# A hybrid encoder layer: the norm's statistics as a step of their own, the skip product behind the decay weighting, three half units at the dt place

**Profile.** How to read it: one execution, slowest core, us unless ns; L and a number is a source line. 1 busy time by engine, 2 the same in 40 slices (tenths; PEclk the granted TensorE clock), 3 DMA queues, 4 the chain that set the end, 5 groups by cost and what they waited for, 6 DMA issues and landing times.

```text
span 1757.4 us, 31882 instructions; the slowest of 8 cores (1751.9 to 1757.4 us)
## 1 busy us (share of the span) xinstructions
PE 1571.3 (89%) x10898; PEld 961.8 (55%) x11048; DVE 953.7 (54%) x1506; ACT 595.4 (34%) x937; POOL 484.9 (28%) x519
## 2 busy tenths in 40 slices
PE   3776789899998999999998999899999999887993
PEld 2443545577446754576446754566446754565463
DVE  2557246574656646575637546574638546573113
ACT  2434313333333343344234343334234333333101
POOL 1221032012910164013701082014600181014504
PEclk9868889999999999999999999999999999998997
DMA  9999978723564265624554244524562355322532
GB/s 192 188 156 171 124 173 192 173 67 124 182 175 117 70 192 156 174 67 145 180 189 98 99 169 157 159 92 140 173 203 74 109 165 168 105 96 90 169 122 81
DMA packets 68374, 249.41 MB, mean 142 GB/s; under 512 B 8310, under 2 KB 8566, under 8 KB 67484
## 3 DMA queue, kind: packets, MB, share of 16 engines
q1 hardware_dynamic: 54368, 193.71, 35.1%
q0 software_dynamic: 13552, 53.11, 16.9%
q10 hardware_dynamic: 300, 0.55, 0.1%
HBM read 257.49 MB, written 39.87 MB: 169 GB/s over the span
## 4 chain that ended last, share of the span: by engine, by line
PE 78%; DVE 8%; issue 6%; DMA 3%; ACT 3%; POOL 1%; DVEq 0%; ACTq 0%; POOLq 0%; SPq 0%
PE bank L854 34%; PE bank L886 14%; PE bank L683 9%; PE bank L824 7%; PE bank L670 3%; DMA sb_slot<-wscr 2%; DVE sb_l_st L1102 2%; PE bank L739 1%; DVE sb_hb L1303 1%; DMA sb_hT<-x 1%; PE bank L649 1%; PE bank L743 1%; DVE sb_F L1167 1%; PE bank L833 1%; PE bank L754 1%
## 5 line engine op out<-in xcount | busy, mean ns | idle before, releaser
L854 PE MATMUL bank<-sb_hT,sb_slot 128*128 128x512 bf16 x2756 | 606.1, 379 | 5.5 <-DVE sb_hT L1310 1.4
L854 PEld LDWEIGHTS bank<-sb_hT,sb_slot 128*128 128x128 bf16 x2816 | 274.7, 98 | 332.2 <-issue 3.0
L886 PE MATMUL bank<-sb_slot,sb_act 128*128 128x256 bf16 x2816 | 337.0, 275 | 6.9 <-DVE sb_act L1330 3.3
L886 PEld LDWEIGHTS bank<-sb_slot,sb_act 128*128 128x128 bf16 x2816 | 274.4, 99 | 53.6 <-issue 12.4
L1330 DVE TENSOR_TENSOR sb_act<-sb_sgf,bank 128x512 bf16<-128x512 f32 x176 | 118.6, 684 | 279.9 <-PE bank L854 271.0
L1068 ACT ACTIVATE sb_sgf<-bank 128x512 f32<-128x512 f32 x176 | 105.1, 597 | 405.6 <-PE bank L854 376.7
L1167 DVE SCALAR_TENSOR_TENSOR sb_F<-sb_pre,sb_cf,sb_F 128x512 f32<-128x512 bf16 x192 | 223.0, 1163 | 19.5 <-ACT sb_F L975 6.1
L683 PE MATMUL bank<-sb_xT,sb_slot 128*128 128x512 bf16 x743 | 177.9, 394 | 22.7 <-ACT sb_act L954 11.0
L504 POOL TENSOR_TENSOR sb_hb<-sb_hb,sb_cf 128x1024 f32<-128x1024 f32 x62 | 152.1, 2453 | 8.9
L502 POOL TENSOR_TENSOR sb_hb<-sb_hb,sb_cf 128x1024 f32<-128x1024 f32 x62 | 154.0, 2484 | 0.7
L683 PEld LDWEIGHTS bank<-sb_xT,sb_slot 128*128 128x128 bf16 x768 | 76.8, 101 | 111.9 <-issue 33.9
(11 more groups left out here) (212 smaller groups left out, 1769.9 us busy)
## 6 DMA issues: line engine op xcount, KB each, us to landing
sb_slot<-wscr SPq DMA_DIRECT2D x297, 512.0 KB, 4.5
sb_hb<-x SPq DMA_DIRECT2D x32, 512.0 KB, 9.0
y<-sb_hb POOLq DMA_DIRECT2D x32, 512.0 KB, 3.2
wscr<-wp POOLq DMA_DIRECT2D x30, 512.0 KB, 67.3
sb_slot<-wscr SPq DMA_DIRECT2D x32, 384.0 KB, 5.7
sb_hT<-x POOLq DMA_DIRECT2D x32, 256.0 KB, 9.4
sb_slot<-wp POOLq DMA_DIRECT2D x9, 512.0 KB, 21.3
wscr<-sb_slot SPq DMA_DIRECT2D x9, 512.0 KB, 9.3
```

The costliest lines, as they stand in the source:

```text
L854: m = e.matmul(pt, sl[:, kc, cols(jj)], hT[:, kc, :], start=kc == 0, stop=kc == 7)
L886: m = e.matmul(pt[:, 0:256], act_b[:, f, cols(b)], w_, start=f == 0, stop=f == 21)
```

**Starting point.**

- median of 3 runs: 1776.05 us (1758.32, 1776.05, 1776.98)
- profiled execution, its own time: 1758.4 us
- its span on the slowest core: 1757.4 us (cores 1751.9 to 1757.4 us)
- granted clock of the cores: 0.962 to 0.968
- TensorE matmuls busy: 1571.3 us, 89% of the span
- VectorE, ScalarE, GpSimd busy: 953.7 us (54%), 595.4 us (34%), 484.9 us (28%)
- chain that ended last: PE 78%, DVE 8%, issue 6%, DMA 3%, ACT 3%
- down projection, L886: 2816 matmuls, 337.0 us busy

**Reference program.**

```python
def trunk_layer(x, ...):                       # x: (4096, 1024) a core, and 64 rows of a running stream
    mix, ... = token_mixers(x, ...)
    h = layer_norm(DEEPNORM_ALPHA * x + mix, ln1_g, ln1_b)
    y = layer_norm(DEEPNORM_ALPHA * h + swiglu(h, w_gate, w_up, w_down), ln2_g, ln2_b)

def token_mixers(x, ...):
    z, xbc, dt_raw, q, k, v = split(x @ w_in)
    xs, bm, cm = split(silu(causal_conv4(xbc)))
    dt = softplus(dt_raw + dt_bias); a = -exp(a_log)
    y = ssd_scan(xs, dt, a, bm, cm, ssm_state) + d_skip * xs      # 8 heads x 64, state 128
    y = gated_rms_norm(y, z, ssm_norm_w)
    o = sink_attention(q, k, v, ...)                              # 8 heads x 64, window 128, ALiBi
    return concat(y, o) @ w_out

def ssd_scan(...):                             # in blocks
    y_diag = (C B^T * decay) @ (dt * xs)
    states = B^T @ (dt * xs * to_end)
```

**Change tried.** The statistics and the small terms of the first norm become a step `os` at the end of the slot, behind `gn` and `MT`; the residual sum stays in `oa`. The norm `ob` goes one slot later, to lag 3, so there is one slot more; what is left of the last two slots goes into the next stage's projections as before. On VectorE the decay weighting (`xdte`) comes ahead of the skip product (`xsD`). Before `dtb`, the cumulative sum of dt, stand three half units of the down projection instead of two, out of the same list.

```diff
--- before.py
+++ after.py
@@ -262,14 +262,14 @@
         def mixer_slots(t):
             blocks = ([(0, 0)] if t == 1 else []) + [(t, b) for b in range(4)]
             slots_ = []
-            steps = [("L", 0, None), ("sc", 0, 0), ("ya", 1, None), ("fa", 0, None), ("sc", 0, 1), ("bb", 1, None),
-                     ("oa", 2, None), ("seg", 0, None), ("st", 1, None), ("pv", 0, None), ("gn", 1, None),
-                     ("MT", 0, None), ("ob", 2, None), ("mt", 1, None)]
+            steps = [("L", 0, None), ("sc", 0, 0), ("ob", 3, None), ("ya", 1, None), ("fa", 0, None), ("sc", 0, 1),
+                     ("bb", 1, None), ("oa", 2, None), ("seg", 0, None), ("st", 1, None), ("pv", 0, None),
+                     ("gn", 1, None), ("MT", 0, None), ("os", 2, None), ("mt", 1, None)]
             if t == 1:
 
                 steps.insert(2, ("mt", 2, None))
                 steps.pop()
-            for k in range(len(blocks) + 2):
+            for k in range(len(blocks) + 3):
                 s_ = []
                 for st, lag, half in steps:
                     if 0 <= k - lag < len(blocks):
@@ -340,14 +340,16 @@
                 ORDER.append(("xb", t + 1, 0))
 
             dn = [("dn", t - 1, u) for u in range(8 * nd(t - 1))] if t > 1 else []
-            before_stage = {"dtb": 2, "ya": 1, "oa": 1, "pv": 1, "mt": 3}
+            before_stage = {"dtb": 3, "ya": 1, "oa": 1, "pv": 1, "mt": 3}
             xts = [("xt", t + 1, c) for c in range(4)] if t + 1 < NT else []
             if t < NT:
                 ms = mixer_slots(t)
-                main = sum(ms[:-1], [])
+                main = sum(ms[:-2], [])
+                end = ms[-2] + ms[-1]
                 first = main.pop([item[0] for item in main].index("sc"))
                 main = [first, ("dta", t, 0), ("dtb", t, 0)] + main
-                last, left = ([], ms[-1]) if t > 1 else (ms[-1][:1], ms[-1][1:])
+                last = [item for item in end if item[0] == "mt"]
+                left = [item for item in end if item[0] != "mt"]
                 queue = list(dn)
                 for item in main:
                     n = before_stage.get(item[0], 0)
@@ -574,8 +576,8 @@
                     e.wait_ge(pool_rms, 2 * gb + 1)
                     e.tensor_tensor(out=rrs[par][:], in0=rms[par][:], in1=cf[:, MHALF:MHALF + 2],
                                     op=ALU.pow).then_inc(pool_rms, 1)
-                elif st == "oa":
-                    e.wait_ge(dve_l1, 3 * no("oa", t, i))
+                elif st == "os":
+                    e.wait_ge(dve_l1, 3 * no("os", t, i))
                     rsqrt(ln1[ix(t, i)]["mv"][:, 1:2], ln1[ix(t, i)], pool_l1, l1n[0])
                     l1n[0] += 3
                 elif st == "ha":
@@ -1047,7 +1049,7 @@
                            in_=bank(BK[("mt", t, i)]).bitcast(BF16)).then_inc(EV[("mt", t, i)][0], 1)
                 elif st == "ob":
                     s = ln1[ix(t, i)]
-                    e.wait_ge(pool_l1, 3 * no("oa", t, i))
+                    e.wait_ge(pool_l1, 3 * no("os", t, i))
                     e.activation(out=rows(t, i)[:], in_=rows(t, i)[:], func=AF.Identity, bias=s["nmr"][:],
                                  scale=s["rstd"][:]).then_inc(act_n1, 1)
                 elif st == "ht" and i % 2 == 0:
@@ -1219,14 +1221,14 @@
                     e.tensor_tensor(out=h3(xdt[par][:]), in0=h3(px),
                                     in1=dtall[:, ix(t, i), :].unsqueeze(2).broadcast_to([128, 8, 64]),
                                     op=ALU.mult).then_inc(dve_xdt, 1)
-                    e.tensor_tensor(out=h3(xsD[par]), in0=h3(px),
-                                    in1=cfc(DSK, 8).unsqueeze(2).broadcast_to([128, 8, 64]), op=ALU.mult).then_inc(EV[("fa", t, i)][0], 1)
                     e.wait_ge(dve_xdt, gb + 1)
                     if gb > 1:
                         e.wait_ge(pe_st, gb - 1)
                     e.tensor_tensor(out=h3(xdte[par]), in0=h3(xdt[par][:]),
                                     in1=e_of(t, 2, i).unsqueeze(2).broadcast_to([128, 8, 64]),
                                     op=ALU.mult).then_inc(dve_xdte, 1)
+                    e.tensor_tensor(out=h3(xsD[par]), in0=h3(px),
+                                    in1=cfc(DSK, 8).unsqueeze(2).broadcast_to([128, 8, 64]), op=ALU.mult).then_inc(EV[("fa", t, i)][0], 1)
                 elif st == "MT":
                     e.wait_ge(*EV[("seg", t, i)])
                     if i == 0:
@@ -1302,6 +1304,8 @@
                     h = rows(t, i)
                     e.scalar_tensor_tensor(out=h[:], in0=h[:], scalar=ALPHA, in1=pair(BK[("oa", t, i)]), op0=ALU.mult,
                                            op1=ALU.add).then_inc(EV[("oa", t, i)][0], 1)
+                elif st == "os":
+                    h = rows(t, i)
                     e.wait_ge(*EV[("oa", t, i)])
                     stats(h, ln1[ix(t, i)], dve_l1, l1n[0])
                     l1n[0] += 3
```

**Effect.** New time over old: 0.9941, so faster.

| | before | after |
|---|---|---|
| median of 20 runs | 1774.89 us | 1756.00 us (1752.74 to 1780.21) |
| ratio | 1 | 0.9941, 95% interval 0.9914 to 0.9968 |
| spans of the cores in the profiled run | 1751.9 to 1757.4 us, median 1754.9 | 1741.0 to 1752.6 us, median 1745.4 |
| granted clock of the cores | 0.962 to 0.968 | 0.955 to 0.968 |

By this comparison the kernel is 0.6% faster. The times of before lie in two groups, seven at 1756.6 to 1759.0 us and eleven at 1774.3 to 1779.6 us (two more are beyond 1930), and the ratio takes in both of them, while 18 of the 20 times after lie at 1752.7 to 1760.0 us. So the ratios of the experiments are not to be laid beside the 0.9941, and the lengths of the phases, worked out from the traces, are the firmer numbers.

A forecast was written before the change was run, and what follows sets the result against it. TensorE, busy 89% of the span, was taken as the bound, so only its stalls count. Terms -8 - 7 + 5 + 10 + 1 = +1 us on 1776; named a little less, 1773 us, range 1753 to 1787.

The forecast's parts named there:

- The wait for gn goes, -7 us: Mixers: the last mask transpose's 7.5 us wait in six stages goes, as two statistics and their aggregate move behind gn: -7 us.
- One more half unit covers the wait for dtA, -8 us: Mixers, seven stages: 11 more down-projection matmuls, 1.3 us, cover nearly all of the 1.2 us wait per stage: -8 us.
- The skip product frees its pair later, +5 us: Second mixer slot: the state product's PSUM pair is freed one 678 ns decay weighting later, seven times: +5 us.
- The longer list delays the hT evictions: Projections: two more side items push the output rows' norm ahead of the first hT eviction, 1.7 us in six stages: +10 us.
- The way to a faster end that the prediction named: ScalarE and VectorE absorb the shifted norm while idle, sparing +10 and half of +5: 1763 us; over 1% faster 0.22.
- The end, +1 us: End of the kernel: another statistic stands in the way of the last norm: +1 us.

**Why the prediction was right in its outcome and wrong in several terms.**

The forecast was 1773 us, no change, from a sum of +1 us; measured was 1756.0 us, a ratio of 0.9941 (0.9914 to 0.9968), within 1% and inside the range of 1753 to 1787 us. In comparisons where before took 1758.4 and 1757.8 us, 1756.0 us is a change of about -2 us, beside the +1 of the sum. That it came so near is in part luck: the mixers won far more than forecast, and stage 2's projections and the clock, which were not in the sum, took some of it back.

The main cause of the measured gain is the statistics of the norm leaving VectorE's way to gn, together with the third half unit at the dt place. These two without the later skip product took 1742.6 us (ratio 0.9915), the third half unit alone 1751.3 us (0.9958), the statistics alone 1759.8 us (1.0003); beside them the later skip product cost 8.6 us in the span of the median core (1736.8 to 1745.4), and the whole change took 1756.0 us. In the whole change the mixers became 21.7 us shorter (658.9 to 637.2), and the projections gave 11.9 us of it back.

- **The wait for gn goes, -7 us.** The mechanism was right, the term was mis-sized. It took the 7.5 us of the named wait in six stages. The same wait stood in two more slots of each stage, 0.4 us each and called "issue", and in the last slot it was 1.35 us by the starts (4.95 us for 33 matmuls in stage 7, 3.60 where none waits) and not 1.2; that makes 2.2 us a stage in seven stages, 15 us. In the first mixer stage, ahead of the 300 us at which the prediction's rows begin, TensorE waited 11.9 us for gn before and 8.4 after. In all about -19 us in the mixers and not -7. Of what the first mixers won, the projections behind them gave more than half back: there TensorE waits for weights from DMA, and from the start of the first mixers to the first gate product the gain was 2.4 us on the median core (130.4 to 128.0).
- **That nothing takes its place.** This the prediction did not ask. With the statistics parted alone the run took 1759.8 us, no change (ratio 1.0003): in each of the two middle slots two evictions of the down projection then stand behind the statistics, and TensorE waits 1.7 us a stage for them instead of 0.5. With the third half unit one stands there and nothing waits; two stand in the last slot, for 0.8 us in stage 4 and 0.5 in stage 7. Four half units bring the 1.7 us back, and the run took 1769.5 us. Whether the statistics meet one eviction or two is decided by whether the count of half units far ahead is odd or even.
- **One more half unit covers the wait for dtA, -8 us.** Right: 8.5 us fell to 1.2, and the third half unit alone took 1751.3 us, 7 us under before. It is worth 17 us beside the parted statistics, by the point above.
- **The skip product frees its pair later, +5 us.** The mechanism was right, the term too small. The state product waits 0.9 us longer and not 0.68, and in the first slot the value product wants such a pair too, 0.4 us, which the sum left out: 1.3 us a stage, about 9 us. With that order put back the kernel took 1742.6 us.
- **The longer list delays the hT evictions (the copies of the transposed h out of PSUM), +10 us.** The mechanism was right, and the size nearly so: 2.3 us in each of the projection phases of stages 4 to 7, 1.1 us in stage 8. With the list's places as before, those phases returned to the lengths of before to 0.1 us, and the run took 1745.8 us. The way to a faster end that the prediction named, that ScalarE and VectorE absorb the later norm, did not come: between 300 and 1650 us the named wait grew from 7.8 to 13.9 us. In stage 3, whose list has one block more (the rows of the running stream), the wait fell from 2.6 to 0.5 us, so over the six stages the term is about +8 us; the places of before brought the 2.6 us back. Why it went the other way there stays open.
- **The end, +1 us.** The wait for the last norm grew from 6.2 to 7.5 us as said; but in the last stage the waits for the state sum and for the hT evictions fell, 3.9 to 2.1 and 3.4 to 1.8 us, and that phase became 5.0 us shorter. With the list's places as before it was 1.7 us shorter: the longer list helps there.

What is open: the mixers won 21.7 us, and these terms come to about 19 of it, but the slowest core won only 4.8 us (1757.4 to 1752.6) and the median core 9.5, as the projections gave 11.9 back. In these 11.9 are the hT evictions, the DMA wait of stage 2 and the clock, in the last section; that each change of order shifts the stretches at the lower clock is seen, why they fall where they do was not tried.

**What to carry to other kernels.**

When a step leaves an in-order engine's path to one consumer, look at what now stands behind it: here the evictions of the filler work inherited the wait, and whether one or two of them did hung on a count of half units set elsewhere in the list. Judge the parts of such a change together, for their effects alone did not add up: on the median core the statistics alone changed the span by -0.1 us, the skip product by +11.8 and the half unit by -9.2, a loss of 2.5 us together, where the whole gained 9.5. Measure repeated waits from start to start in the timeline, since short ones hide under "issue", and when a list is spread over another, adding two items to it moves all the others. Look also for a wait for DMA behind the stretch that gets shorter: here it took back about half of what the first mixers won.

**What the runs showed of the hardware.**

A short stall can cost twice. After, the projection phases of stages 4 and 5 have the same work and the same wait of 2.6 us for an hT eviction (us, busy time of PE, PEld, DVE, ACT, POOL, granted clock):

```profile
599.60:643.00 43.40, 40.62 (x279) 24.60 (x282) 19.52 (x32) 18.26 (x23) 24.20 (x26) 0.96 0.49 166
```

The other one took 41.7 us at clock 1.00. A granted clock of 0.96 in 43.4 us is 3.5 us at 1.2 and the rest at 2.4 GHz, and the phase is 1.7 us longer. What came ahead of it were the norm's transposes, the small matmuls of dt and that stall. The Trainium skill, "TensorE: Matmul & The Clock Gate", section Terms, puts the penalty at the throttled time times the share of the clock that is missing; by that rule it would be an estimate of 1.75 us, and the trace agrees.

All eight traces bear it out. In their projection phases of stages 3 to 8, on all cores, there are 160 with a wait of 2.6 us for an hT eviction: in 90 of them the granted clock fell to 0.5, each time within 1.4 us of the end of that wait. In the 224 whose wait was 0.3 to 1.7 us it never fell. Stage 3, which has the 2.6 us before and not after, lost the drops with the wait. In stage 4 the clock dropped on all eight cores after the change and, with the list's places alone put back, on none. Why the same wait brings a drop on one core and not on another is not shown.

From the first gate phase to the start of the last mixers, the median core had 10.2 us at 1.2 GHz before and 17.1 us after, so about 3 us of the gain went back this way; on cores 6 and 7 the granted clock was besides 0.81 for 10.5 and 7.3 us of it after.
